# Seven block products in place of eight for the gate products, the keys and the queries

**Profile.** How to read it: one execution, slowest core, us unless ns; L and a number is a source line. 1 busy time by engine, 2 the same in 40 slices (tenths; PEclk the granted TensorE clock), 3 DMA queues, 4 the chain that set the end, 5 groups by cost and what they waited for, 6 DMA issues and landing times.

```text
span 1245.2 us, 15351 instructions
## 1 busy us (share of the span) xinstructions
PE 1190.8 (96%) x5924; PEld 601.8 (48%) x5924; DVE 437.9 (35%) x1124; ACT 258.9 (21%) x467; POOL 0.9 (0%) x10
## 2 busy tenths in 40 slices
PE   9999998969999999899999999997599999999998
PEld 7865443425454444244545654542244444444344
DVE  4887422212222223234332384322122232323151
ACT  1513121101222121112412421211112111221121
POOL 0000000000000000000000000000000000000000
PEclk9999999979999999999999999998799999999999
DMA  9967999999999999999722378999999999999980
GB/s 381 388 252 288 394 415 421 428 425 426 425 424 427 423 423 425 421 421 421 321 102 101 133 325 321 402 420 424 425 427 425 424 424 425 425 425 422 421 374 34
DMA packets 50474, 461.64 MB, mean 371 GB/s; under 512 B 5729, under 2 KB 6242, under 8 KB 9186
## 3 DMA queue, kind: packets, MB, share of 16 engines
q1 hardware_dynamic: 48816, 456.09, 88.0%
q10 hardware_dynamic: 1586, 4.57, 1.0%
HBM read 459.60 MB, written 1.05 MB: 370 GB/s over the span
## 4 chain that ended last, share of the span: by engine, by line
PE 83%; DMA 7%; SPq 4%; issue 3%; DVE 2%; ACTq 0%; ACT 0%; DVEq 0%
PE ps L521 80%; DMA weights<-in_experts 6%; SPq L367 3%; PE ps L796 1%; PE ps L627 1%; PE ps L803 1%; SPq L370 1%; DMA xT<-in_xt 1%; DVE x_lo L1461 0%; DVE x_res L1362 0%; PE ps L942 0%; DVE sorting L1435 0%; SPq L417 0%; DVE z L1354 0%; DVE scratch L1354 0%
## 5 line engine op out<-in xcount | busy, mean ns | idle before, releaser
L521 PE MATMUL ps<-weights,xT 128*64 128x512 f32 (+3 forms) x2032 | 514.9, 604 | 43.2 <-issue 37.9
L521 PEld LDWEIGHTS ps<-weights,xT 128*64 128x64 f32 (+2 forms) x2032 | 175.0, 138 | 318.1 <-issue 304.4
L521 PE MATMUL ps<-weights,scratch 128*64 128x512 f32 (+2 forms) x1088 | 289.8, 597 | 1.2 <-DVE scratch L1550 1.2
L521 PE MATMUL ps<-scratch,xT 128*64 128x512 f32 (+2 forms) x384 | 156.7, 563 | 1.4 <-ACT xT L1003 1.4
L521 PEld LDWEIGHTS ps<-weights,scratch 128*64 128x64 f32 (+2 forms) x1088 | 94.9, 139 | 127.2 <-issue 126.2
L1560 DVE SCALAR_TENSOR_TENSOR y_lo<-ps,slot_weight,y_hi 128x512 fp32r<-128x512 f32 x112 | 83.9, 751 | 152.6 <-ACT y_hi L1003 152.6
L1547 DVE TENSOR_TENSOR scratch<-scratch,ps 128x256 f32<-128x256 f32 x56 | 23.6, 421 | 314.0 <-ACT scratch L1003 314.0
L1003 ACT ACTIVATE y_hi<-ps,slot_weight 128x512 fp32r<-128x512 f32 x112 | 76.7, 687 | 251.7 <-PE ps L521 238.9
L1003 ACT ACTIVATE scratch<-ps 128x256 f32<-128x256 f32 (+2 forms) x70 | 27.9, 399 | 435.1 <-PE ps L521 428.4
L1003 ACT ACTIVATE xT<-ps 128x512 f32<-128x512 f32 x132 | 77.5, 598 | 100.2 <-PE ps L521 84.9
L521 PE MATMUL ps<-onehot,x_hi 128*128 128x256 f32 x448 | 91.2, 289 | 0.9 <-DVE onehot L1469 0.9
(11 more groups left out here) (195 smaller groups left out, 701.5 us busy)
## 6 DMA issues: line engine op xcount, KB each, us to landing
weights<-in_experts SPq DMA_DIRECT2D x90, 2048.0 KB, 20.3
weights<-in_experts SPq DMA_DIRECT2D x140, 1024.0 KB, 24.4
scratch<-in_experts SPq DMA_DIRECT2D x18, 2048.0 KB, 21.7
scratch<-in_experts SPq DMA_DIRECT2D x24, 1024.0 KB, 22.2
weights<-in_pgate SPq DMA_DIRECT2D x8, 1024.0 KB, 27.3
weights<-in_wkv SPq DMA_DIRECT2D x8, 1024.0 KB, 26.4
weights<-in_win SPq DMA_DIRECT2D x7, 1024.0 KB, 19.8
weights<-in_shared SPq DMA_DIRECT2D x6, 1024.0 KB, 10.4
```

The source lines that it names most:

```text
L521: return nc.tensor.matmul(out, lhsT, rhs, start=first, stop=last, skip_group_check=shared_bank)
```

**Old kernel.**

| what | value |
|---|---|
| time, median of 3 | 1248.57 us (1247.98 to 1248.84) |
| profiled execution, its own time | 1247.01 us |
| its span | 1245.2 us |
| granted TensorE clock, mean | 0.982 |
| PE busy | 1190.8 us (96%) |
| PEld busy | 601.8 us (48%) |
| DVE busy | 437.9 us (35%) |
| ACT busy | 258.9 us (21%) |
| DMA | 461.64 MB, mean 371 GB/s |

**Task.**

```python
for i in range(DEPTH):
    if i < N_A_LAYERS:
        mix = rglru_block(x, ...)
    else:
        if i == N_A_LAYERS:
            k_blk, v_blk, k_mean = shared_kv(x, kv_ln_g, kv_ln_b, w_kv, cos, sin)   # layer_norm(x) @ w_kv, rope on keys
        mix = moba_attention(x, b_w_q[j], b_w_o[j], k_blk, v_blk, k_mean, cos, sin) # x @ w_q, rope
    x = layer_norm(DN_ALPHA * x + mix, ln_g[i, 0], ln_b[i, 0])
    ffn = moe_ffn(x, ...)                                                           # 64 experts, 8 per token
    x = layer_norm(DN_ALPHA * x + ffn, ln_g[i, 1], ln_b[i, 1])
    x = x + (p[i] @ ple_w[i]) * jax.nn.sigmoid(x @ ple_gate_w[i])
```

**Modification.** In each of the four products the eight block products give way to seven, by a scheme in which VectorE forms four sums or differences of weight blocks (t1 to t4, 128 x 2048 each, written to free or spent weight slots), four of token blocks (s1 to s4, 128 x 512) and adds the products together afterwards. The seventh gate product is run in two column halves, so the count of its events is eight. The queries' first product stands between the turns of the second token block and the middle products of the keys; `rope` now reads SBUF, where the sums stand, and not a copy made by ScalarE for each quarter. The turns of the normed tokens and the values are as before. Two of the loads of the values' weights, those of the mixer's output weights, and one expert's wait for other events; the two weight sums of layer 1's mixer are made after the last rotation.

```diff
+SEVEN = ("mix0", "pg0", "keys0", "query0", "mix1", "pg1")
+SUM_ORDER = {"mix": ("t1", "t2", "s1", "s2", "s4", "s3", "t3", "e", "t4"),
+             "pg": ("t1", "t2", "s1", "s2", "s4", "s3", "t3", "t4"),
+             "keys": ("t1", "t2", "s1", "s2", "s4", "s3", "t3", "t4"),
+             "query": ("t1", "s1", "s2", "s4", "s3", "t2", "t3", "t4")}
+FIRST_OUT = {"mix0": 1, "pg0": 2, "keys0": 4, "query0": 5, "mix1": 8, "pg1": 9}
...
+            sp.wait_ge(S("ple_mm"), 1)
+            sp.wait_ge(S("pgate_mm"), 4)
+            sp.wait_ge(S("sums"), sums_at["pg0", "t4"])
+            for i in range(1, 3):
                 load(f"wv{i}", wkv_d[1, i])
-            sp.wait_ge(S("ple_mm"), 1)
-            sp.wait_ge(S("pgate_mm"), TC * 2)
+            sp.wait_ge(S("pgate_mm"), GATE)
+            sp.wait_ge(S("k_mm"), 3)
+            sp.wait_ge(S("sums"), sums_at["keys0", "t2"])
             for i in range(4):
                 load(f"wo{i}", wo_d[i])
-            sp.wait_ge(S("k_mm"), TC * 2)
+            sp.wait_ge(S("k_mm"), KQ)
+            sp.wait_ge(S("q_mm"), 4)
+            sp.wait_ge(S("sums"), sums_at["query0", "t4"])
             sp.wait_ge(S("x2_out"), TC * 2)
             expert(1, 2)
-            sp.wait_ge(S("q_mm"), TC * 2)
...
+                stage = f"pg{L}"
+                bank_of = GATE_BANK
+                def product(b, lhs, weight, first=True):
+                    for k in range(4):
+                        m = mm(bank(bank_of[b]), lhs[:, k, :], weight[:, k, :], first and k == 0, k == 3, not first)
+                    m.then_inc(S("pgate_mm"), 1)
+                def last_product(i):
+                    if i == 0:
+                        pe.wait_ge(S("sums"), sums_at[stage, "t4"])
+                        pe.wait_ge(S("gate_sum"), 4 * L + 1)
+                    else:
+                        pe.wait_ge(S("pgate"), 5 * L + 1)
+                        if L == 0:
+                            pe.wait_ge(S("gate_sum"), 4 * L + 2)
+                    for k in range(4):
+                        m = mm(bank(GATE_LAST[L][i], T), gate_lhs(1, 1)[:, k, :], gate_weight(L, 0, 0)[:, k, i * T:i * T + T],
+                               k == 0, k == 3)
+                    m.then_inc(S("pgate_mm"), 1)
                 ple(L, 0, 0)
                 ple(L, 0, 1)
                 turn(x_res, 0, 0, "xT_mm", "x2_out", 4 * L + 1)
                 ple(L, 1, 1).then_inc(S("ple_mm"), 1)
                 pe.wait_ge(S("xT_out"), 12 * L + 4 + 2)
-                pgate(0, 0)
+                arrived(pe, f"pg0_{L}")
+                arrived(pe, f"pg1_{L}")
+                product("A", gate_lhs(0, 0), gate_weight(L, 0, 0))
                 turn(x_res, 1, 2, "xT_mm", "x2_out", 4 * L + 3)
-                pgate(0, 1)
+                arrived(pe, f"pg2_{L}")
+                arrived(pe, f"pg3_{L}")
+                pe.wait_ge(S("first_out"), FIRST_OUT[stage])
+                product("A", gate_lhs(0, 1), gate_weight(L, 1, 0), False)
+                pe.wait_ge(S("sums"), sums_at[stage, "s1"])
+                product("C", GSUM[0], gate_sum(0))
                 pe.wait_ge(S("xT_out"), 12 * L + 4 + 4)
-                pgate(1, 0)
+                pe.wait_ge(S("sums"), sums_at[stage, "s2"])
+                product("B", GSUM[1], gate_sum(1))
+                pe.wait_ge(S("first_out"), FIRST_OUT[stage] + 1)
+                pe.wait_ge(S("sums"), sums_at[stage, "s4"])
+                product("C", GSUM[3], gate_weight(L, 1, 1), False)
+                pe.wait_ge(S("sums"), sums_at[stage, "t3"])
+                product("D", GSUM[2], gate_weight(L, 0, 1))
                 if L == 0:
-                    turn(x_res, 0, 0, "xT_mm", "x_out", 1)
+                    turn(x_res, 0, 4, "xT_mm", "x_out", 1)
+                last_product(0)
+                if L == 0:
                     pe.wait_ge(S("norm_z"), 1)
-                    turn(z, 0, 4, "hT_mm")
-                pgate(1, 1)
+                    pe.wait_ge(S("gate_sum"), 1)
+                    turn(z, 0, 0, "hT_mm")
+                last_product(1)
...
+            def kq_product(stage, b, lhs, weight, first=True):
+                for k in range(4):
+                    m = mm(bank(KQ_BANK[stage][b]), lhs[:, k, :], weight[:, k // 2, k % 2, :], first and k == 0, k == 3, not first)
+                m.then_inc(S(KQ_MM[stage]), 1)
+            def kq_second(stage):
+                pe.wait_ge(S("first_out"), FIRST_OUT[stage])
+                kq_product(stage, "A", kq_lhs(stage, 0, 1), kq_weight(stage, 1, 0), False)
+            def middle_products(stage):
+                pe.wait_ge(S("sums"), sums_at[stage, "t1"])
+                pe.wait_ge(S("sums"), sums_at[stage, "s1"])
+                kq_product(stage, "C", GSUM[0], kq_sum(stage, 0))
+                pe.wait_ge(S("sums"), sums_at[stage, "t2"])
+                pe.wait_ge(S("sums"), sums_at[stage, "s2"])
+                kq_product(stage, "B", GSUM[1], kq_sum(stage, 1))
+                pe.wait_ge(S("first_out"), {"keys0": 6, "query0": 7}[stage])
+                pe.wait_ge(S("sums"), sums_at[stage, "s4"])
+                kq_product(stage, "C", GSUM[3], kq_weight(stage, 1, 1), False)
+                pe.wait_ge(S("sums"), sums_at[stage, "t3"])
+                pe.wait_ge(S("sums"), sums_at[stage, "s3"])
+                kq_product(stage, "D", GSUM[2], kq_weight(stage, 0, 1))
+            def kq_last(stage):
+                pe.wait_ge(S("sums"), sums_at[stage, "t4"])
+                kq_product(stage, "last", kq_lhs(stage, 1, 1), kq_weight(stage, 0, 0))
             for i in range(4):
                 arrived(pe, f"wk{i}")
-            pe.wait_ge(S("xT_out"), 8 + 2)
+            pe.wait_ge(S("hT_out"), 4)
+            kq_product("keys0", "A", kq_lhs("keys0", 0, 0), kq_weight("keys0", 0, 0))
             pe.wait_ge(S("hT_out"), KC)
-            project(hkT, "wk", 0, 0, 0, "k_mm")
-            turn(x_res, 1, 2, "xT_mm", "x_out", 3)
+            kq_second("keys0")
+            pe.wait_ge(S("x_out"), len(OUT_PIECES))
             pe.wait_ge(S("norm_z"), 2)
             turn(z, 1, 6, "hT_mm")
-            project(hkT, "wk", 0, 1, 1, "k_mm")
+            turn(x_res, 1, 2, "xT_mm")
+            for i in range(4):
+                arrived(pe, f"wq{i}")
+            pe.wait_ge(S("xT_out"), 8 + 2)
+            kq_product("query0", "A", kq_lhs("query0", 0, 0), kq_weight("query0", 0, 0))
             pe.wait_ge(S("xT_out"), 8 + 4)
             pe.wait_ge(S("hT_out"), 2 * KC)
-            project(hkT, "wk", 1, 0, 2, "k_mm")
+            middle_products("keys0")
             heads(0, 0, 2)
-            project(hkT, "wk", 1, 1, 3, "k_mm")
-            for i in range(4):
-                arrived(pe, f"wq{i}")
-            project(xT, "wq", 0, 0, 4, "q_mm")
+            kq_last("keys0")
+            kq_second("query0")
             heads(1, 2, 4)
-            project(xT, "wq", 0, 1, 5, "q_mm")
-            project(xT, "wq", 1, 0, 6, "q_mm")
+            middle_products("query0")
             heads(0, 4, 6)
-            project(xT, "wq", 1, 1, 7, "q_mm")
+            kq_last("query0")
...
+            def first_gate_product(L):
+                act.wait_ge(S("pgate_mm"), GATE * L + 1)
+                a(joint, PS[:, GATE_BANK["A"], :], ACT.Copy).then_inc(S("first_out"), 1)
...
+                first_gate_product(L)
                 copy_xT(3 * L + 1, 1, 2)
-                gate(L, 0, 1)
+                gate(L, 0)
+                fifth_gate_product(L)
+                gate(L, 1)
...
             deviation(KV_NORM, 0)
-            gate(0, 1, 0)
-            kv_gain(0, 4)
-            gate(0, 1, 1)
+            gate(0, 2)
+            kv_gain(0, 0, range(0, 4))
+            gate(0, 3)
+            kv_gain(0, 0, range(4, 8))
+            gate(0, 4)
+            first_product_out("keys0")
             deviation(KV_NORM, 1)
-            tokens_out(1, "k_mm", "copied", 0, 0, 0)
...
+            def gate_sums(L):
+                stage = f"pg{L}"
+                a11, a21, a12, a22 = gate_lhs(0, 0), gate_lhs(1, 0), gate_lhs(0, 1), gate_lhs(1, 1)
+                b12 = gate_weight(L, 0, 1)
+                arrived(dve, f"pg0_{L}")
+                arrived(dve, f"pg1_{L}")
+                v.tensor_tensor(gate_sum(0), b12, gate_weight(L, 0, 0), ALU.subtract).then_inc(S("sums"), 1)
+                arrived(dve, f"pg2_{L}")
+                arrived(dve, f"pg3_{L}")
+                dve.wait_ge(S("sums"), sums_at[stage, "t1"])
+                v.tensor_tensor(gate_sum(1), gate_weight(L, 1, 1), gate_sum(0), ALU.subtract).then_inc(S("sums"), 1)
+                dve.wait_ge(S("xT_out"), 12 * L + 4 + 4)
+                added(GSUM[0], a21, a22).then_inc(S("sums"), 1)
+                dve.wait_ge(S("sums"), sums_at[stage, "s1"])
+                v.tensor_tensor(GSUM[1], GSUM[0], a11, ALU.subtract).then_inc(S("sums"), 1)
+                dve.wait_ge(S("sums"), sums_at[stage, "s2"])
```

(241 more changed lines are left out.)

48 lines of the change are left out of this document (21 added, 27 removed).

**After the run.** Change in run time: -0.8%.

The changed kernel took 1238.16 us, median of 4 runs (1237.61 to 1238.53), against 1248.47 us (1247.98 to 1248.84) for the kernel before, whose 1248.57 us above was the median of three of the same four executions: 10.3 us less, a ratio of 0.992 with a 95% interval of 0.9907 to 0.9932. The profiled execution took 1237.61 us, its span is 1235.8 us.

The account below looks back on a forecast made before the run. The prediction took TensorE to set the time from layer 0's gate products to the queries. It summed -13.7 us of block products, +4.4 of waits and +1.0 of tail to -9, so about 1240.0 us, range 1236.5 to 1244.0.

Parts of the forecast that it names:

- TensorE bounds the stretch: From layer 0's gate products to the queries TensorE runs without a gap; four block products of 3.43 us leave, 13.7 us.
- The stream of the second layer's expert weights shifts along: Layer 1's experts: TensorE's own progress releases their weight stream, so it was let shift along whole; no separate size given.
- VectorE has room for 47 us of sums: VectorE gets sixteen weight sums of 2.28 us and sixteen operand sums of 0.68 us, with room but not always in time.
- The waits, 4.4 us in the sum: TensorE's waits from layer 0's gates through keys and queries: about 0.4, 2, 1 and 1 us, entered as 4.4 us lost.
- Layer 0's gates: Gate products of layer 0: about 0.4 us lost to waits.
- the keys' middle products: In the keys' product: the turned tokens and operand sums hold the middle products about 1 us.
- the operand sums hold the queries' middle products about 1 us: In the queries' product: operand sums behind the last rotation of the keys hold the middle products about 1 us.
- the chain of last joins, sigmoid, gating, statistics and norm: Before the keys and the turns of the second token block: this chain costs about 2 us.
- The tail loses 1 us: Layer 1's gates: the last quarter is added from PSUM before its sigmoid while VectorE still gates, about 1 us more.
- The other side: Keys and queries: handovers wait for weight sums in lockstep, eight of sixteen on the path, 18.3 us, 1253 us; slower 0.04.

**Why the prediction was right, step by step.**

The main cause: four block products of 3.43 us left TensorE, 13.7 us, in stretches where TensorE set the time; 3.0 us came back as handovers between the gates of layer 0 and the queries and 0.7 us as a longer tail on VectorE. That makes 10.0 us in the two traces, where 10.3 us lie between the medians (1248.47 and 1238.16 us). It was shown by giving TensorE the work back: with one block product of each of the four run twice, and sums, loads and order left new, the kernel took 1252.06 us, and the two stages grew by 10.3 and 3.5 us.

The forecast was 1240.0 us. Its own terms, 13.7 us gained, 4.4 us lost in waits and 1.0 us in the tail, add up to 8.3 us and not to the 9 that it wrote, so they give 1240.3 us. Between those 8.3 us and the 10.0 us of the traces lie 1.4 us of waits and 0.3 us of tail that did not come. Below, the stretch is the one from the first gate product of layer 0 to the first product of the values: 89.4 us before, 82.1 us changed.

- *TensorE bounds the stretch, and a block product is worth the distance between starts.* Right. 3.43 us before and after. The duration in a matmul's row (0.59 us) would have given 4 x 8 x 0.59 = 18.9 us for the four block products of 8 instructions each; the distance of 0.43 us gives 13.7.
- *The stream of the second layer's expert weights shifts along.* Right: from the mixer's output product of layer 1 to its gates 502.5 us before, 502.6 us after, with the weights arriving at 408 GB/s in both. That the two agree to 0.1 us is luck: in the other runs, none of which edited that stage, it took between 501.2 and 504.3 us.
- *VectorE has room for 47 us of sums, though not always in time.* Right. In the stretch VectorE went from 26.6 to 67.8 us busy of 82.1 and TensorE lost 3.0 us. The prices held: a weight sum took 2.28 to 2.29 us. The Trainium skill, VectorE: DVE Perf Modes, section "The TRN2 errata — SBUF-src ops pay a fixed extra latency per instruction", gives (N + 151)/0.96 ns for a float32 add of two tensors, 2.29 us for N = 2048; the trace agrees.
- *The waits, 4.4 us in the sum.* Too large by 1.4 us: 3.0 measured. Layer 0's gates lost 0.4 us, as foretold, and the keys' middle products 1.1 us (1 foretold), behind VectorE's turned tokens and operand sums as foretold. Two steps failed.
- *The first that failed: the operand sums hold the queries' middle products about 1 us.* They held them for nothing. VectorE had the first operand sum at 640.36 us and TensorE came for it at 642.25 us; the first middle product needs that one sum and the first weight sum, not all of them. The second weight sum, which the next product needs, ended at 644.62 us, 1.1 us before TensorE asked for it.
- *The second: before the keys and the turns of the second token block, the chain of last joins, sigmoid, gating, statistics and norm costs about 2 us.* It was 1.4 us, and most of it had another cause. The keys' first product started 0.3 us late, when ScalarE had copied the normed first block out of PSUM behind a sigmoid; that part is the chain. 1.0 us was ScalarE's copy of the keys' first product out of the bank that the second accumulates into, which the prediction did not have. The norm of the second block was ready at 612.57 us, 0.9 us before TensorE turned it.
- *The tail loses 1 us.* 0.7 us: the last stage went from 32.3 to 29.6 us where 3.43 us of products left. With that gate product alone back at eight block products it took 32.2 us.
- *The other side: VectorE and TensorE in lockstep, each handover waiting for a weight sum, 1253 us.* It did not come. The fourth weight sum of the keys, the queries and layer 1's gates made twice (6.9 us more of VectorE) left the time at 1238.75 us and the stretch at 82.1 us. But the rival was right about one thing: the second weight sum of the keys and the queries made twice (4.6 us) lengthened the stretch by 2.5 us. That kernel took 1242.21 us; of the 4.0 us more, 2.5 are shown to be the sums'. What counted was which sum, not how many.

What the prediction did not name is how much the place of the queries' first product holds up. With it behind the keys' middle products TensorE stood idle for 4.4 us, waiting for the second token block's operands, and then ran four block products in 16.3 instead of 13.8 us at a granted clock of 0.50: 5.9 us more in the stretch, 1242.56 us in all. The 1.1 us wait that is left in the changed kernel was for VectorE's copy of turned tokens, which stands behind two operand sums; with TensorE's wait for it set one product later the stretch fell from 82.1 to 80.9 us.

**To carry to other kernels.**

A product traded for sums on another engine pays at its distance from start to start, and only where the engine that loses it sets the time; read that distance, not the duration of a row. Then walk both in-order queues through the handovers: the sum that ends just before its product is the one that costs, and a product of another matrix whose operands are ready is what to put there. Where one event guards both a value and a free bank, wait for it at the first product that needs it.

**What the runs showed of the hardware.**

An idle time of TensorE cost more than itself. After 0.78 and 0.94 us of idle in the changed kernel, and after 2.0 us where the second weight sums were made twice, the granted clock stayed at 1.00. With the queries' first product moved behind the keys' middle products TensorE stood idle for 4.4 us, and the clock was at 0.50 from 620 to about 625 us, the lower of the two levels, 1.2 instead of 2.4 GHz, and four block products took 2.5 us longer. The Trainium skill, TensorE: Matmul & The Clock Gate, section "What's actually happening", says the same of the two levels, half rate after idleness and the full rate once the engine has been kept busy; the rows agree.

Accumulating onto a product that another engine must first copy out of the bank cost the round trip: 4.45 us from start to start of the keys' first two products against 3.43, with 0.60 us of it ScalarE's copy.
